# Attention with the values stationary, the inverse sums as rows, and the results split by pairs of units

**Trace summary.** One profiled execution on the slowest core, in us unless ns is written; L12 is line 12 of the kernel. 1 busy time (PEld: TensorE's weight loads), 2 busy tenths in 40 slices (PEclk: granted clock), 3 DMA queues, 4 the chain that ended last, 5 costly groups with the idle time before them and its releaser, 6 DMA issues.

```text
span 2876.5 us, 45714 instructions
## 1 busy us (share of the span) xinstructions
PE 2675.5 (93%) x19614; PEld 2464.5 (86%) x19614; DVE 1510.5 (53%) x2087; ACT 1301.5 (45%) x1757; POOL 416.9 (14%) x491
## 2 busy tenths in 40 slices
PE   6789998899999999999999968999999999999999
PEld 4679876799898898989897858979899899898897
DVE  2444455544555544835544975544544544745554
ACT  3443344433456543444534555344545543444533
POOL 0012110111104221304120001200000021304120
PEclk9889999899999999999999989999999999999999
DMA  7446642466448355435455304545233255434453
GB/s 311 147 168 245 242 165 103 155 261 229 148 160 112 109 196 200 176 118 184 161 190 183 147 26 163 196 150 193 87 146 119 98 195 206 162 132 174 170 191 139
DMA packets 67960, 478.81 MB, mean 166 GB/s; under 512 B 7920, under 2 KB 8112, under 8 KB 11440
## 3 DMA queue, kind: packets, MB, share of 16 engines
q1 hardware_dynamic: 63936, 464.85, 44.1%
q0 software_dynamic: 3824, 11.05, 2.8%
HBM read 474.79 MB, written 1.08 MB: 165 GB/s over the span
## 4 chain that ended last, share of the span: by engine, by line
PE 58%; DVE 5%; ACT 2%; issue 1%; POOL 0%; DVEq 0%; ACTq 0%
PE ps L936 14%; PE ps L605 9%; PE ps L607 9%; PE ps L606 9%; PE ps L635 3%; PE ps L636 3%; PE ps L637 3%; DVE cv L1777 3%; PE ps L867 2%; PE ps L1016 1%; PE ps L683 1%; PE ps L849 1%; PE ps L835 1%; ACT xs L1081 1%; DVE X L1472 1%
## 5 line engine op out<-in xcount | busy, mean ns | idle before, releaser
L1406 DVE TENSOR_TENSOR w_lo<-w_raw,w_hi 128x2048 fp32r<-128x2048 f32 x389 | 895.9, 2305 | 731.3 <-ACT w_hi L1081 730.3
L1081 ACT ACTIVATE w_hi<-w_raw 128x2048 fp32r<-128x2048 f32 x389 | 744.5, 1914 | 459.5 <-PE ps L936 346.0
L605 PE MATMUL ps<-H_hi,w_hi 128*128 128x256 f32 x3168 | 890.6, 281 | 18.5 <-POOL H_lo L1885 11.7
L606 PE MATMUL ps<-H_lo,w_hi 128*128 128x256 f32 x3168 | 883.1, 279 | 0.0
L607 PE MATMUL ps<-H_hi,w_lo 128*128 128x256 f32 x3168 | 882.8, 279 | 0.0
L605 PEld LDWEIGHTS ps<-H_hi,w_hi 128*128 128x128 f32 x3168 | 600.6, 190 | 33.2 <-issue 19.9
L606 PEld LDWEIGHTS ps<-H_lo,w_hi 128*128 128x128 f32 x3168 | 601.3, 190 | 0.0
L607 PEld LDWEIGHTS ps<-H_hi,w_lo 128*128 128x128 f32 x3168 | 601.3, 190 | 0.0
L635 PE MATMUL ps<-w_hi,H_hi 128*128 128x256 f32 x1248 | 354.3, 284 | 7.2 <-POOL H_lo L1885 3.8
L636 PE MATMUL ps<-w_lo,H_hi 128*128 128x256 f32 x1248 | 350.3, 281 | 0.0
L637 PE MATMUL ps<-w_hi,H_lo 128*128 128x256 f32 x1248 | 349.6, 280 | 0.0
(11 more groups left out here) (215 smaller groups left out, 2826.4 us busy)
## 6 DMA issues: line engine op xcount, KB each, us to landing
w_raw<-weights_dram SPq DMA_DIRECT2D x437, 1024.0 KB, 4.8
Y<-rows_in_dram POOLq DMA_DIRECT2D x9, 512.0 KB, 4.1
gate_row<-gate_rows POOLq DMA_DIRECT2D x6, 512.0 KB, 5.2
bias_raw<-rel_bias_dram POOLq DMA_DIRECT2D x32, 96.0 KB, 5.8
consts<-consts_in_dram SPq DMA_DIRECT2D x1, 2880.0 KB, 13.9
Y<-ctx_in_dram SPq DMA_DIRECT2D x1, 1024.0 KB, 7.4
X<-x_in_dram SPq DMA_DIRECT2D x1, 1024.0 KB, 9.9
out_dram<-X SPq DMA_DIRECT2D x2, 512.0 KB, 2.7
```

Source lines behind the costliest of these rows:

```text
L605: mm(out, whi[:, cols], hi, start=first, stop=False, skip_group_check=True)
L606: mm(out, whi[:, cols], lo, start=False, stop=False, skip_group_check=True)
L1081: return nc.scalar.activation(*a, **k)
L1406: V.tensor_tensor(w_lo[:, slot, :], w_raw[:, slot, :], whole(w_hi)[:, slot, :], ALU.subtract).then_inc(lo_done, 1)
```

**Old kernel.**

- time, median of 3 runs: 2888.23 us (2881.77 to 2889.98)
- profiled execution: 2878.28 us, span 2876.5 us
- TensorE matmul busy: 2675.5 us (93%)
- VectorE busy: 1510.5 us (53%)
- ScalarE busy: 1301.5 us (45%)
- GpSimd busy: 416.9 us (14%)
- chain that ended last: PE 58%, DVE 5%, ACT 2%

**Task.**

```python
p = jax.nn.softmax(jnp.concatenate([s_win, s_ctx, sk], axis=-1), axis=-1).astype(v.dtype)
o = (jnp.einsum('bnkgqj,bnjkd->bnqkgd', p[..., :nw], vw)
     + jnp.einsum('bnkgqj,bjkd->bnqkgd', p[..., nw:nw + C], v_ctx))
...
s = jnp.einsum('bghnqd,bghnkd->bghnqk', qb, kwin).astype(jnp.float32) * (Dh ** -0.5)
s = jnp.where(mask, s, MASK_VALUE)
p = jnp.exp(s - mx)
o = jnp.einsum('bghnqk,bghnkd->bghnqd', p.astype(v.dtype), vwin).astype(jnp.float32) / den[..., None]
```

**Change tried.** The values become the stationary operand (128 keys by 64 columns) and the turned probabilities (128 keys by 128 queries) move; the two units of a pair write the two column halves of one bank, so a result is already feature by token. One more matmul a unit, with the inverse sums broadcast over 64 columns as stationary operand and the identity moving, lays the inverse sums out as rows beside it. VectorE copies these rows and multiplies, ScalarE rounds to the high part and GpSimd subtracts to the low part, pair by pair. Transposes and splits at the end are gone, the turned probabilities have three buffers, and what follows an attention waits for single pairs or for the maxima.

```diff
-        at["ot"] += kw["banks"]
-        free[:] = [2, 3, 0, 1]
+        at["pu"] += units // 2
+        free[:] = [0, 1, 2, 3]
...
-        O = over("O", 40, [P, 2, D])
+        weighed = over("weighed", 40, [P, 8, P])
+        inverse_rows = over("inverse_rows", 44, [P, 2, P])
...
-        probT_d = Y[:].rearrange("p b d -> p (b d)")[:, 0:12 * P].rearrange("p (u k) -> p u k", u=2)
+        probT_d = [Y[:].rearrange("p b d -> p (b d)")[:, 0:3 * T], Y[:].rearrange("p b d -> p (b d)")[:, 3 * T:6 * T],
+                   over("probT_d2", 36, [P, 3 * T])[:]]
...
+        def o_place(ph, i):
+
+            first = {"ev": 4, "od": 0, "dil": 4 * ph.get("half", 0)}[ph["which"]]
+            return first + i // 2, slice(i % 2 * P, i % 2 * P + P)
...
-                if plan[plan.index(ph) - 1]["kind"] == "attend":
-                    pe.wait_ge(ot_lo, ph["at"]["ot"])
+                behind_attend = plan[plan.index(ph) - 1]["kind"] == "attend"
+                if behind_attend:
+                    pe.wait_ge(s_max, ph["at"]["u"])
...
+                    if j == 1 and behind_attend:
+                        pe.wait_ge(o_lo, ph["at"]["pu"])
...
-                def weigh(u):
-                    h, _ = unit(u)
-                    pe.wait_ge(pt_copy, u0 + u + 1)
-                    if u >= 2:
-                        pe.wait_ge(o_evac, u0 + u - 1)
+                def weigh(i):
+
+
+                    bank = 6 + i % 2
+                    pe.wait_ge(pt_copy, u0 + 2 * i + 2)
+                    if i >= 2:
+                        pe.wait_ge(o_evac, p0 + i - 1)
                     for k in range(blocks):
                         b = k % 2
-                        if which == "ev":
-                            vv = ev_v if lat and k < 2 else ev_vc
-                            val = vv[:, b, 64 * (h // 4):64 * (h // 4) + 64]
-                        elif which == "od":
-                            val = (v if k < 2 else vc)[:, b, 64 * h:64 * h + 64]
-                        else:
-                            val = dv[:, k // 2, b, 64 * h:64 * h + 64]
-                        last = mm(ps[:, 6 + u % 2, 0:64], turned[:, u % 2, k * P:k * P + P], val,
-                                  start=k == 0, stop=k == blocks - 1)
+                        for e in range(2):
+                            h, _ = unit(2 * i + e)
+                            if which == "ev":
+                                vv = ev_v if lat and k < 2 else ev_vc
+                                val = vv[:, b, 64 * (h // 4):64 * (h // 4) + 64]
+                            elif which == "od":
+                                val = (v if k < 2 else vc)[:, b, 64 * h:64 * h + 64]
+                            else:
+                                val = dv[:, k // 2, b, 64 * h:64 * h + 64]
+                            mm(ps[64 * e:64 * e + 64, bank, 0:P], val, turned_of(which, 2 * i + e)[:, k * P:k * P + P],
+                               start=k == 0, stop=k == blocks - 1)
+                    pe.wait_ge(p_inv, u0 + 2 * i + 2)
+                    for e in range(2):
+                        inverse = small[:, (u0 + 2 * i + e) % 8, 5:6].broadcast_to([P, 64])
+                        last = mm(ps[64 * e:64 * e + 64, bank, P:2 * P], inverse, ident, start=True, stop=True)
                     last.then_inc(o_done, 1)
...
-                        weigh(2 * i - 3)
+                        weigh(i - 2)
                     if 1 <= i <= n // 2:
                         turn_p(2 * i - 1)
-                        weigh(2 * i - 2)
                     if i < ph["with_ada"]:
                         t = ph["at"]["t"] + i
                         if i >= 1:
                             pe.wait_ge(ada_evac, tiles[t][2])
                         columns = ada_rows_of(t, 1)
-
-                pe.wait_ge(o_evac, u0 + n)
-                outs = dO if which == "dil" else O
-                for k in range(ph["banks"]):
-                    for c in range(2):
-                        for b in range(2):
-                            last = nc.tensor.transpose(
-                                ps[:, k, (2 * c + b) * P:(2 * c + b + 1) * P],
-                                outs[:, b, (2 * k + c) * P:(2 * k + c + 1) * P], ident)
-                    last.then_inc(ot_done, 1)
...
-                        first = n - prev["banks"]
+                        first = n - prev["units"] // 8
                         if o >= first:
-                            pe.wait_ge(ot_lo, at["ot"] - prev["banks"] + o - first + 1)
+                            pe.wait_ge(o_lo, prev["at"]["pu"] + 4 * (o - first) + 4)
...
-                    pe.wait_ge(pt_copy, at["u"])
-                    pe.wait_ge(o_evac, at["u"])
+                    pe.wait_ge(s_max, at["u"])
+                    pe.wait_ge(ada_evac, sum(k == "ada" for k, *_ in tiles[:at["t"]]))
...
-                for u in range(n + 2):
-                    if u >= 2:
+                for u in range(n + 5):
+                    if 2 <= u < n + 2:
                         w = u - 2
                         act.wait_ge(pt_done, u0 + w + 1)
-                        if w >= 2:
-                            act.wait_ge(o_done, u0 + w - 1)
+                        if w >= 3:
+                            act.wait_ge(o_done, p0 + (w - 3) // 2 + 1)
                         src = ps[:, 4:6, :].rearrange("p b f -> p (b f)") if which == "dil" else ps[:, 4 + w % 2, :]
-                        A(turned[:, w % 2, 0:width], src[:, 0:width], ACT.Copy).then_inc(pt_copy, 1)
+                        A(turned_of(which, w)[:, 0:width], src[:, 0:width], ACT.Copy).then_inc(pt_copy, 1)
+                    if u % 2 == 0 and u >= 6:
+                        i = u // 2 - 3
+                        c, tok = o_place(ph, i)
+                        act.wait_ge(o_evac, p0 + i + 1)
+                        A(hi[:, c, tok], weighed_of(which, i), ACT.Copy).then_inc(o_hi, 1)
...
-                hi = S_hi if which == "dil" else H_hi
-                first = {"ev": 4, "od": 0, "dil": 4 * ph.get("half", 0)}[which]
-                for k in range(ph["banks"]):
-                    act.wait_ge(ot_done, ph["at"]["ot"] + k + 1)
-                    A(hi[:, first + 2 * k:first + 2 * k + 2, :], ps[:, k, :].rearrange("p (c t) -> p c t", c=2),
-                      ACT.Copy).then_inc(ot_hi, 1)
...
+                kept, rows = (2, inverse_rows_d) if which == "dil" else (8, inverse_rows)
...
-                for u in range(n + 3):
+                for u in range(n + 4):
...
-                    if u >= 3:
-                        w = u - 3
-                        h, b = unit(w)
-                        s = small[:, (u0 + w) % 8]
-                        dve.wait_ge(o_done, u0 + w + 1)
+                    if 2 <= u < n + 2:
+                        s = small[:, (u0 + u - 2) % 8]
+                        dve.wait_ge(p_exp, u0 + u - 1)
                         if which == "ev":
                             link(V.tensor_tensor(s[:, 3:4], s[:, 3:4], s[:, 4:5], ALU.add))
-                        link(V.reciprocal(s[:, 5:6], s[:, 3:4]))
-                        V.tensor_scalar(outs[:, b, 64 * h:64 * h + 64], ps[:, 6 + w % 2, 0:64], s[:, 5:6],
-                                        None, ALU.mult).then_inc(o_evac, 1)
+                        V.reciprocal(s[:, 5:6], s[:, 3:4]).then_inc(p_inv, 1)
+                    if u % 2 == 1 and u >= 5:
+                        i = u // 2 - 2
+                        dve.wait_ge(o_done, p0 + i + 1)
+                        if i >= kept:
+                            dve.wait_ge(o_lo, p0 + i - kept + 1)
+                        if i >= 2:
+                            dve.wait_ge(o_evac, p0 + i - 1)
+                        link(V.tensor_copy(rows[:, i % 2, :], ps[:, 6 + i % 2, P:2 * P]))
+                        V.tensor_tensor(weighed_of(which, i), ps[:, 6 + i % 2, 0:P], rows[:, i % 2, :], ALU.mult).then_inc(o_evac, 1)
...
-                hi, lo = (S_hi, S_lo) if which == "dil" else (H_hi, H_lo)
-                first = {"ev": 4, "od": 0, "dil": 4 * ph.get("half", 0)}[which]
-                for k in range(ph["banks"]):
-                    dve.wait_ge(ot_hi, ph["at"]["ot"] + k + 1)
-                    V.tensor_tensor(lo[:, first + 2 * k:first + 2 * k + 2, :],
-                                    ps[:, k, :].rearrange("p (c t) -> p c t", c=2),
-                                    whole(hi)[:, first + 2 * k:first + 2 * k + 2, :],
-                                    ALU.subtract).then_inc(ot_lo, 1)
...
-                if ph["which"] != "od":
+                which, p0, pairs = ph["which"], ph["at"]["pu"], ph["units"] // 2
+
+                def lower(i):
+                    hi, lo = (S_hi, S_lo) if which == "dil" else (H_hi, H_lo)
+                    c, tok = o_place(ph, i)
+                    pool.wait_ge(o_hi, p0 + i + 1)
+                    G.tensor_tensor(lo[:, c, tok], weighed_of(which, i), whole(hi)[:, c, tok],
```

(69 more changed lines are left out.)

**Outcome.** The kernel now needs 0.85% less time.

The changed kernel takes 2865.25 us, the median of 7 runs (2849.23 to 2868.94); the kernel before took 2888.98 us beside it (7 runs, 2881.77 to 2899.57). The ratio is 0.9915, with a 95% interval of 0.9894 to 0.9936: faster. The profiled execution took 2860.63 us.

What follows compares the result with a forecast made beforehand. TensorE was taken to bound the dilated attention, with a loop through VectorE limiting the gain; 10 (dilated) + 5 (windowed) + 10.5 (ends) - 4 (neighbourhood subtractions) = 21.5 us saved, so 2867 us, range 2848 to 2885 us.

Steps and rivals of the forecast that it cites:

- The passes cost half: Dilated attention's weighing: column halves overlap, some 0.055 us a pass against about 0.11; 2.6 us per pair become 1.3 us.
- A dilated pair gives 0.65 us: Dilated attention: of 1.1 us saved per pair, 0.65 us comes through, over 16 pairs 10 us.
- the loop of scores, maximum and maximum: Dilated attention: loop through VectorE, next scores wait on the pair's second maximum; takes about 4.8 us, limiting the gain.
- The ends give 10.5 us: Ends of five attentions lose their transposes: 0.58 us wait and 1.97 us work in neighbourhood, some 2 us in each other.
- The neighbourhood attention gains nothing in its loop and loses 4 us to GpSimd's subtractions: Neighbourhood loop: GpSimd's bias, waiting for DMA, sets the pace; two 0.5 us subtractions behind four odd heads add 4 us.
- The windowed attentions give 5 us beside their ends: Two windowed attentions: 16 pairs with fewer blocks than the dilated ones, saving 5 us.
- The way to the other side: Weighing: halves do not overlap, inverses add 0.4 us to each of 48 pairs; 2903 us; chance of slower 0.09.

**Why the prediction was right.**

The prediction was 2867 us from a saving of 21.5 us; measured were 2865.25 us and a saving of 23.7 us by the medians. The main cause is that the weighing passes run on two column halves at a time: a pair of the dilated attention takes 4.78 us where it took 5.53 us, and with both units put on the same half it took 6.31 us and the whole kernel 2903.5 us, against 2890.0 us before the change. That mechanism was forecast. That the sum came so near is in part luck, as its terms missed in both directions. In the two profiled executions the saving is 18.0 us, and it divides as follows: 8.5 us between the first and the last pair of the dilated halves (10 forecast), 3.2 us there in the windowed attentions (5 forecast), 5.7 us from the last pair's scores to the next product with weights (10.5 forecast), and 0.7 us in the neighbourhood attention's loop, where a loss of 4 us had been forecast. So three terms were 8.2 us too high in all, and the loss that did not come was worth 4.7 us the other way.

- *The passes cost half.* Right. 24 passes took 2.58 us before (two blocks of 1.29 us) and 1.25 us after. Before, what moves did not set the spacing. In the kernel before, in the windowed attention, the weight loads of a matmul that moves 2 columns and those of the weighing, which moves 64, follow each other alike:

```profile
489.47 0.53 PEld L653 LDWEIGHTS ps<-consts,ada_rows 128*128 128x128 f32 x4
...
489.92 0.53 PEld L867 LDWEIGHTS ps<-ev_v,probT 128*128 128x128 f32 x4
...
490.36 0.53 PEld L867 LDWEIGHTS ps<-ev_vc,probT 128*128 128x128 f32 x4
```

  Four passes take 0.45 us (489.47 to 489.92) and 0.44 us (489.92 to 490.36): what moves does not matter there. The Trainium skill's page "TensorE: Matmul & The Clock Gate", section "LDWEIGHTS (loading the stationary operand)", says that the load goes by the columns, and its formula gives 107 ns for 128; the trace agrees with 0.11 us. That the load alone sets the pace is not shown by this: passes that load 64 columns and move 128, all on one half, came 0.107 us apart too. What the runs show is that each half keeps this pace and that two halves keep it at the same time. The Trainium skill's page "TensorEngine Tiling (Array Packing)", section "Performance Considerations", advises this very swap with two column tiles for a narrow moving operand; the trace agrees, 0.052 us a pass on two halves against 0.107 us on one.

- *A dilated pair gives 0.65 us.* The size was near (0.75 us), but the step behind it was wrong. The prediction held that the loop of scores, maximum and maximum would stop the gain at 4.8 us, and read VectorE's 0.94 us wait for a weighing as part of the loop. Taking the results after the second maximum in the old kernel removed that wait and left the pair at 5.53 us and the time at a ratio of 1.0002 (0.9980 to 1.0025) to the kernel before. In the changed kernel TensorE has no wait in the loop; that its pair came to 4.78 us, next to the 4.8 us forecast for that loop, is chance. TensorE's sum is 1.49 us for scores with the switch behind them, 0.81 us for a turning with a switch, 1.25 us of weighing, 0.43 us of inverse rows with a switch, and 0.80 us for the other turning: 4.78 us. So 1.33 us were saved, and the inverse rows and the switches between full and halved columns (0.17 us each, which the prediction did not count) took back 0.58 us of it. The Trainium skill's page "TensorEngine Tiling (Array Packing)", section "Key Properties", says that a change of the tiling mode drains the engine, without a price; the trace fits this with 0.17 us of idle weight loading at each.

- *The ends give 10.5 us.* Too much: from the start of the last pair's scores to the next product with weights the five stretches fell from 72.7 to 67.0 us, 5.7 us in all, though the cheaper weighing of the last pairs is counted in. The neighbourhood attention's grew by 1.0 us, the others fell by 0.5 to 2.3 us. The prediction counted what goes and left out the waits that the new order brings. At the end of the first dilated half, before and then after:

```profile
2091.88 1.09 PE L896 MATMUL ps<-consts,dO 128*128 128x128 f32 x8 [0.58 <-DVE dO L1673]
...
2094.55 0.39 PE L635 MATMUL ps<-w_hi,H_hi 128*128 128x256 f32 x1 [1.57 <-DVE S_lo L1681]
```

```profile
2077.41 0.84 PE L869 MATMUL ps<-consts,prob_d 128*128 128x128 f32 x6 [0.99 <-ACT Y L1098]
...
2081.63 0.32 PE L891 MATMUL ps<-probT_d,dv 128*64 128x128 f32 x1 [0.90 <-ACT Y L1098]
```

  TensorE no longer waits 0.58 us for the last result and 1.57 us for its split, but 0.99 and 0.90 us for ScalarE's copies of the turned probabilities. With a wait and the transposes put back at each end of the changed kernel these stretches took 77.3 us, 10.3 us more, and the time rose from a ratio of 0.9915 to one of 0.9950 to the kernel before. That prices the old work on top of the new waits; it is not what the change won.

- *The neighbourhood attention gains nothing in its loop and loses 4 us to GpSimd's subtractions, against 2.5 us won at its end.* What holds the loop was right: with the bias loads of 14 heads left out this stage fell from 68.7 to 58.0 us. The sizes were not. Up to the scores of its sixth pair the loop won 2.2 us (18.3 to 16.1 us). The steps with the subtractions then lost about 2 us and not 4: two of them took 0.87 us where 1.0 was taken, and two heads took 8.4 us where they had taken 7.9, over four such steps. The end lost 1.0 us, as the last head's bias came late, TensorE waited for what hangs on it and then ran 3.5 us at a granted clock of 0.51; with the bias loads left out it took 8.1 us against 10.8 us before. In all 68.4 us became 68.7 us, where 1.5 us more had been forecast.

- *The windowed attentions give 5 us beside their ends.* Too much: 3.2 us came between their first and last pairs, and the two stages fell by 7.0 us in all, ends included, where 9 had been forecast.

- *The way to the other side.* The case against the change was priced at 2903 us, for halves that do not overlap. With the overlap taken away the kernel took 2903.5 us. The direction is shown, but that the sums agree is chance: this case took 0.4 us more a pair and 10.5 us won at the ends, and a dilated pair took 0.78 us more (6.31 against 5.53 us), while the ends won nothing (75.9 against 72.7 us).

The five attentions account for 18.0 us in the two profiled executions; the 5.7 us that lie between this and the medians were not traced to the change. What lies outside the attentions moved by up to 15 us between profiled executions, whatever the edit.

**What to carry to other kernels.**

Where products with a narrow moving operand come at a fixed pace that does not fall with what moves (here 0.11 us a pass for 2 and for 64 columns), make the narrow side stationary and put two independent products on the two column halves; both on the same half made this kernel slower than it had been (2903.5 against 2890.0 us). A wait that shows on an engine beside the bound one may cost nothing: taking VectorE's 0.94 us wait out of the old loop left a pair at 5.53 us. Ask of each stage what paces it: the same edit gave 7.4 us in the first half of the dilated attention and nothing where the DMA engines were busy nine tenths of the time. And price work that goes away together with the waits that the new order brings: the ends won 5.7 us, where putting the old work back cost 10.3 us.

**What the runs showed of the hardware.**

At the same granted clock of 1.00 and with TensorE busy throughout, the projection between the two dilated halves ran at two paces. First the kernel before, then the changed one, over 100 us:

```profile
core 0: us, PE busy (x) PEld busy (x) DVE busy (x) ACT busy (x) POOL busy (x), PEclk, DMA share, GB/s
2100.00:2200.00 100.00, 100.00 (x853) 100.00 (x853) 48.03 (x65) 47.39 (x58) 0.00 (x0) 1.00 0.48 177
```

```profile
2085.00:2185.00 100.00, 100.00 (x884) 100.00 (x883) 50.06 (x66) 48.63 (x59) 0.00 (x0) 1.00 0.50 180
```

853 and 884 matmuls are 117 and 113 ns each, for the same instructions. That stage took 104.5 us in the changed kernel and 104.7 us with the bias loads left out, and 108.2 to 109.6 us in the kernel before and in the other three experiments; so it does not follow the change, and it moved one stage by 3.7 us. What sets it was not found.
